# A two-layer hybrid decoder on eight cores: the order of the first loads, of the first block sums, and of a head's projections

## The chip, the cores and the metric

The kernel runs on the 8 cores of one Trainium2 chip, the same program on each core, with two sequences of the batch per core and nothing exchanged between cores. The time is the device time of the slowest core, in microseconds. TensorE is the matrix engine, ScalarE (ACT) does activations, VectorE (DVE) the other elementwise work, POOL (GpSimd) masks score tiles and issues the weight loads, and SP issues the loads and stores of activations.

## The reference

Sixteen meta tokens are put ahead of 2048 positions of width 1024; two layers follow, and a final norm. What a layer computes, cut to what matters:

```python
def hybrid_layer(h, ...):
    hn = rmsnorm(h, g_mix)
    z = hn @ w_in
    u, c_q, c_kv, k_rope, gate_a, gate_b = jnp.split(z, IN_OFFSETS, axis=-1)
    a = pool_mixer(u, pool_w, pool_scale)            # causal means over 2, 4, 8, 16 positions
    q = (rmsnorm(c_q, q_norm_g) @ w_uq)              # 16 heads of 64 + 32 (rotary)
    kv = (rmsnorm(c_kv, kv_norm_g) @ w_ukv)          # 16 heads of 64 key + 64 value
    b = mla_attention(q_nope, rope(q_rope), k_nope, rope(k_rope), v)   # causal softmax
    merged = sigmoid(gate_a) * (a @ w_pa) + sigmoid(gate_b) * (b @ w_pb)
    h = h + merged @ w_o
    hn = rmsnorm(h, g_ffn)
    return h + (silu(hn @ w_gate) * (hn @ w_up)) @ w_down
```

c_q (256 wide), c_kv (128) and k_rope (32) are called the latents below. All products are done in bfloat16 with float32 accumulation.

## The kernel before, in words

Activations lie transposed, channels on the 128 partitions and positions along the free axis. A sequence of 2064 positions is cut into 6 blocks of 344 (`BLK`, `NB`); a block of h is 8 chunks of 128 channels. The two blocks in work use the two halves of `h`, `nx` and `hn` in turn.

The program is written out in Python: every helper appends an instruction to the list of its engine, and waits are derived from the buffers that an instruction reads and writes (`Prog.op`, `Prog.dma`, `Prog._collect`). A buffer keeps its last writer and its readers; a writer waits for both, a reader for the writer. A DMA that is told to read a buffer is recorded as its reader. Each engine runs its list in the order in which it was written, so a waiting instruction holds all that stand behind it on its engine. Weight tiles come through three buffers `wb` (`wtile`, line 403, issued on POOL up to three tiles ahead) and the projection weights of attention through two buffers `wa` (`load_wa`, line 507, also on POOL).

**The first pipeline** is `first_alone` (line 1147): the latents of sequence 0, layer 0, with nothing beside them. `load_first` loads block 0 of x in four pieces of two chunks each. For each block: `squares` (ScalarE squares the 8 chunks into `nx`), `sums` (TensorE sums the squares with a matrix of ones, ScalarE makes the reciprocal root, VectorE's 8 norm instructions are put aside in a list), `lat_units` (four latent products z of 8 matmuls each, with copies out and squares on ScalarE, then the norm sums of c_q, `u[3]`, and of c_kv, `t`), and `normed` (writes out the norm instructions that were put aside, stores the normed block, starts the load of the block after next). The norm of block i+1 is written out after the fourth product of block i.

**The weave** (line 181) merges two lists of units of work by their estimated cost: attention of one sequence and layer is the main list, the token work (gates, merging, feed-forward) of another is the fill. There are four attentions. Beside the first one there is little fill: the latents of sequence 1 and the first pooling products. Beside the other three the fill is a whole layer of one sequence.

**Attention** (line 512) runs 16 heads one after another. A head has 41 score tiles (`per`): 4, 8, 12 and 16 tiles of 128 keys for four blocks of 512 queries, and one small tile for the last 16 queries. A step makes score tile j on TensorE, its exponential on ScalarE and, where it is on the diagonal, its mask on POOL, and multiplies tile j-5 with the values. Beside the tiles of head h, the keys, queries and values of head h+1 are made (`proj`, line 520): 13 units, 5 for keys (one matmul of 512 columns, one copy), 5 for queries (two matmuls, on VectorE one copy and one product with the rotary table), 3 for values (8 small matmuls, one copy). Every fourth head a reload of `wa` follows the last unit. In the first attention the copies for keys and values are made on VectorE too, in the others on ScalarE (`ev`). All of these, and the turns of finished output blocks and the latent products, take their PSUM bank from `dps` (line 428): two banks in the first attention (`deep`), three later. Score tiles have a ring of their own.

When a unit of `proj` is taken is said by two lines in the loop over steps (line 687), where `nxt` is the list of those still to do:

```python
                if nxt and j % 2 == 1:
                    units.append(nxt.pop(0))
```

Of the kernel before, what the change touches and what calls it, by code (L numbers as in the profile page):

```python
# [176 lines left out]
def mm_ns(n, cols):  # L177
    return n * (cols / 2.4 + 2.5)
# [32 lines left out]
def build_program():  # L211
# [9 lines left out]
    ident_d = dram("ident", [128, 128], F32, "ExternalInput")  # L221
# [5 lines left out]
    with ExitStack() as st:  # L227
        used = [0]

        def sbt(n, s, d):  # L230
            used[0] += int(np.prod(s[1:])) * (4 if d == F32 else 2)
            return st.enter_context(nc.sbuf_tensor("sb_" + n, s, d))

        rope = sbt("rope", [128, L], F32)
        ones = sbt("ones", [128, 128], BF16)
        ident = sbt("ident", [128, 128], BF16)
        meta = sbt("meta", [128, KC * NM], F32)
        smalls = sbt("smalls", [128, DEPTH * SM_N], F32)
        invc = sbt("invc", [128, 64], F32)
# [47 lines left out]
        P = Prog(nc)  # L287
# [4 lines left out]
        def ring(name, n):  # L292
            return [Buf("%s%d" % (name, i)) for i in range(n)]

        wbB, waB = ring("wb", 3), ring("wa", 2)
# [8 lines left out]
        hB = [[Buf("h%d_%d" % (b, c)) for c in range(KC)] for b in range(2)]  # L304
        hnB = [[Buf("hn%d_%d" % (b, c)) for c in range(KC)] for b in range(2)]
        nxB = [[Buf("nx%d_%d" % (b, c)) for c in range(KC)] for b in range(2)]
# [9 lines left out]
        cst = {k: Buf(k) for k in ["meta", "rope", "smalls", "invc", "ident", "ones", "poolw0", "poolw1"]}  # L316
# [70 lines left out]
        def DMA(eng, out, in_, sem, reads=(), writes=(), beside=None):  # L387
            return P.dma(eng, lambda e: e.dma_start(out=out, in_=in_), sem, reads, writes, beside)  # L388

        worder = [(0, TW), (0, TW), (3, TW)]  # L390
        for n in range(NS * DEPTH):
            l, s = n // NS, n % NS
# [10 lines left out]
        def wtile(idx, n, keep=0):  # L403

            t = wtaken[0]
            assert worder[t] == (idx, n), (t, worder[t], idx, n)
            wtaken[0] += 1
            while wissued[0] < min(len(worder), t - keep + 3):
                j = wissued[0]
                wissued[0] += 1  # L410
                i, (jx, jn) = j % 3, worder[j]
                DMA("pool", WB[i][:, :jn], wst[jx, :, :jn], wsem[i], (), [wbB[i]])
            return WB[t % 3], wbB[t % 3]
# [71 lines left out]
        def consts(*which):  # L485
            for k, t, d_ in [("smalls", smalls, smalls_d), ("rope", rope, rope_d), ("invc", invc, invc_d)]:
                if k in which:
                    DMA("sp", t[:], d_, P.new_dma_sem(), (), [cst[k]])

        def constants():  # L490
            load_wa(0, 0, 0)
            load_wa(0, 0, 1)
            for k, t, d_ in [("ident", ident, ident_d)]:
                DMA("pool", t[:], d_, P.new_dma_sem(), (), [cst[k]])
            for l in range(DEPTH):
                DMA("pool", poolw[:, l], poolw_d[l].rearrange("g c d -> c g d"), P.new_dma_sem(), (), [cst["poolw%d" % l]])

# [6 lines left out]
        def blks(t0, n):  # L504
            return range(t0 // BLK, (min(t0 + n, L) - 1) // BLK + 1)

        def load_wa(s, l, t):
            DMA("pool", WA[t % 2][:], wst[l * NT_LAYER + 1 + t // 2, :, t % 2 * 1536:(t % 2 + 1) * 1536], wasem[t % 2],
                (), [waB[t % 2]])


        def attention(s, l, ev):
# [52 lines left out]
            def next_wa(t):  # L565
                if t + 2 < 4:
                    load_wa(s, l, t + 2)
                elif (s, l) != (1, 1):
                    load_wa(1 - s, l + s, t - 2)
# [13 lines left out]
            per = len(tiles) // NH  # L583
# [61 lines left out]
            def turn(c, qb):  # L645
                q0, qn = QB[qb]
                r = (c * len(QB) + qb) % 2
                x = dps()
                if qn == 16:
                    MM1(PS[x][:, 0:16], bp[0:16, 16, :], ident[0:16, 0:16], True, True, [bpB[qb], cst["ident"]], [PSB[x]])  # L650
                else:
                    for u in range(4):
                        MM1(PS[x][:, u * 128:(u + 1) * 128], bp[:, qb * 4 + u, :], ident[:, :], True, True,
                            [bpB[qb], cst["ident"]] if u == 0 else (), [PSB[x]] if u == 0 else (), u == 3)
                ECPY(ev, bst[r][:, :qn], PS[x][:, :qn], [PSB[x]], [bstB[r]])
                DMA("sp", bS[sl, :, c, q0:q0 + qn], bst[r][:, :qn], bssem[r], [bstB[r]], [bSB[sl][qb][c]])

            def step(j):
                if j >= LA:
                    values(j - LA)  # L660
                if j < len(tiles):
                    score(j)
                for t in tq:
                    t[0] -= 1
                while tq and tq[0][0] <= 0:
                    turn(*tq.pop(0)[1:])

            nxt = []
            for j in range(len(tiles) + LA + 7):
                c = 0.0  # L670
                if j < len(tiles):
                    hd, qb, ki, first, lastt = tiles[j]
                    if j % per == 0:
                        assert not nxt
                        nxt = proj(hd + 1) if hd + 1 < NH else []
                    if ki is None:
                        c += 18 * 45.0
                    else:
                        d = max(0, ki * 128 - QB[qb][0])
                        c += mm_ns(1, 512 - d)  # L680
                if LA <= j < len(tiles) + LA:
                    hd, qb, ki, first, lastt = tiles[j - LA]
                    c += 17 * 45.0 if ki is None else 45.0 * (4 - max(0, ki - QB[qb][0] // 128))
                if j == len(tiles) - per // 2:
                    units.append((0.0, lambda: next_wa(NH // 4 - 1)))
                units.append((c, lambda j=j: step(j) if j < len(tiles) + LA else [turn(*t[1:]) for t in tq] + [tq.clear()]))
                if nxt and j % 2 == 1:
                    units.append(nxt.pop(0))
                if nxt and nxt[0][0] == 0.0:
                    units.append(nxt.pop(0))  # L690
# [31 lines left out]
        def meta_in():  # L722
            CPY(h[:, 0, :, 0:NM], meta[:, :].rearrange("p (c t) -> p c t", c=KC), [cst["meta"]], hB[0])

        def load_h(s, l, i, early=False):
            b = i % 2
            if l == 0:
                lo, hi = max(i * BLK, NM), (i + 1) * BLK
                xs = xT[s].rearrange("(c p) t -> p c t", p=128)
                pre = P._collect((), hB[b])  # L730
                if early:
                    meta_in()
                DMA("sp", h[:, b, :, lo - i * BLK:], xs[:, :, lo - NM:hi - NM], hsem[b], (), hB[b], pre if early else None)
            else:
                DMA("sp", h_t[:, b * KC * BLK:(b + 1) * KC * BLK], hS[s, i], hsem[b], [hSB[s][i]], hB[b])

        def load_first():
            xs = xT[0].rearrange("(c p) t -> p c t", p=128)
            for c in range(0, KC, 2):
                pre = P._collect((), hB[0][c:c + 2])  # L740
                CPY(h[:, 0, c:c + 2, 0:NM], meta[:, :].rearrange("p (c t) -> p c t", c=KC)[:, c:c + 2, :], [cst["meta"]],
                    hB[0][c:c + 2])
                DMA("sp", h[:, 0, c:c + 2, NM:], xs[:, c:c + 2, 0:BLK - NM], P.new_dma_sem(), (), hB[0][c:c + 2], pre)
# [403 lines left out]
        def first_alone():  # L1147
            wl = {}
            consts("smalls")
            load_first()  # L1150
            wl[0] = wtile(0, TW)
            load_h(0, 0, 1)
            consts("rope", "invc")
            constants()

            def squares(i):
                for m in range(KC):
                    square(i % 2, m)

            def sums(i):  # L1160
                put("n", norm_fin(i % 2, 0, SM_GMIX, nx, nxB))

            def normed(i):
                flush()
                store_hn(0, 0, i)
                if i + 2 < NB:
                    load_h(0, 0, i + 2)

            squares(0)
            sums(0)  # L1170
            normed(0)
            squares(1)
            for i in range(NB):
                if i + 1 < NB:
                    sums(i + 1)
                u, t = lat_units(0, 0, i, wl, "act")
                for c, f in u[:3] + u[4:]:
                    f()
                if i + 1 < NB:
                    normed(i + 1)  # L1180
                for c, f in u[3:4] + t:
                    f()
                flush()
                if i + 2 < NB:
                    squares(i + 2)
# [104 lines left out]
```

How the kernel before makes its waits and increments, by code:

```python
            def run(e, engine):  # L144
                for waits, fn, inc, dsi in self.ops[e]:
                    for (k, a, v) in waits:
                        engine.wait_ge(esem[a] if k == "e" else dsem[a], v)
                    if fn is None:
                        continue
                    ins = fn(engine)
                    if dsi is not None:
                        ins.then_inc(dsem[dsi], 16)
                    elif inc:
                        ins.then_inc(esem[e], 1)
```

## Time and profile before

| | |
|---|---|
| three runs | 4746.55, 4750.06, 5162.48 us, median 4750.06 |
| the profiled execution | 4746.01 us, slowest core's span 4744.5 us |
| spans of the 8 cores | 4728.3 to 4744.5 us |
| mean granted clock of TensorE, by core | 0.980 to 0.985 of full |
| TensorE matmuls busy | 4387.0 us (92%) |
| VectorE, ScalarE, POOL busy | 2179.5 (46%), 2314.2 (49%), 554.3 us (12%) |

All rows are of core 5, the slowest. Times in rows are microseconds from the start of the span; a busy time of TensorE is the union of its matmuls, which are pipelined. A row of the view by windows gives the stretch, its length, and then the busy time (and number of instructions) of TensorE's matmuls, of its weight loads, of VectorE, ScalarE and POOL, the granted clock of TensorE, the busy share of the DMA engines, and GB/s. A row of waits gives who waited, for whom, the sum, how often and the longest. A row of the view in order of time gives start, busy time, engine, source line, operation, output<-input, shapes, count, and the idle time before it with what ended it. Line numbers are mostly those of helpers (L342 is every matmul, L350 every activation, L356 and L353 two kinds of VectorE instruction, L377 a VectorE copy, L388 a DMA), so tiles tell more than lines.

In the page's forty slices of the span TensorE is busy 40% of the first 119 us, 70 to 80% until about 590 us, and 90% and more after that.

### The profile page before, as it was taken

Reading aid. Unit: us, or ns where it says so; the run is one execution under the profiler, and the core shown is the slowest. Engines: PE = TensorE matmul, PEld = TensorE weight load, DVE = VectorE, ACT = ScalarE, POOL = GpSimd, SP = SyncE. Lnnn points to the kernel's source line nnn. Section 1 sums busy time; section 2 is a strip of 40 time slices with the busy share of each in tenths; the row PEclk is TensorE's granted clock in tenths of the full one; section 3 lists DMA queues with packets and bytes.
Section 4 is the critical chain, followed back from the end, with each engine's and each line's share of the span. In section 5 each row is a group of like instructions: output and inputs, shape, how many; then the busy total and the mean of one; then the engine's idle time right before and its main releaser. Section 6 shows DMA issues by size and latency. Waiting matters only on the chain.

```text
span 4744.5 us, 110179 instructions; the slowest of 8 cores (4728.3 to 4744.5 us)
## 1 busy us (share of the span) xinstructions
PE 4387.0 (92%) x37800; PEld 2879.5 (61%) x37800; DVE 2179.5 (46%) x4532; ACT 2314.2 (49%) x5031; POOL 554.3 (12%) x1479
## 2 busy tenths in 40 slices
PE   4777799999999989999999999999999999999998
PEld 2444466666666656666666666666666666666665
DVE  3666544354354354454444444435435434444443
ACT  3677755455465465455455454545545543222221
POOL 0111111111111111111111111111111111000000
PEclk8899999999999999999999999999999999999999
DMA  6210255565555555564565455556455456586675
GB/s 151 75 50 26 57 94 98 104 139 97 103 136 93 97 133 97 98 143 91 108 138 91 96 127 95 98 103 138 88 100 124 80 100 154 109 157 129 133 138 100
DMA packets 153464, 508.47 MB, mean 107 GB/s; under 512 B 16480, under 2 KB 94432, under 8 KB 127200
## 3 DMA queue, kind: packets, MB, share of 16 engines
q0 software_dynamic: 56496, 348.45, 42.4%
q1 hardware_dynamic: 96432, 152.99, 10.2%
q8 instruction: 323, 5.29, 0.5%
q14 instruction: 213, 1.74, 0.1%
HBM read 782.31 MB, written 67.50 MB: 179 GB/s over the span
## 4 chain that ended last, share of the span: by engine, by line
PE 83%; DVE 6%; issue 4%; ACT 4%; DMA 2%; SPq 0%; DVEq 0%; POOL 0%; ACTq 0%; POOLq 0%
PE ps L342 83%; ACT sb_pt L350 1%; DVE sb_qh L377 1%; DMA sb_h<-xT 1%; DMA sb_bx<-bS 1%; DVE sb_nx L356 1%; ACT L350 1%; DVE sb_qh L353 1%; DVE sb_hn L356 1%; DVE sb_h L356 0%; ACT sb_nx L350 0%; DVE sb_act L363 0%; DVE sb_kh L377 0%; ACT sb_rstd L350 0%; ACT sb_sg L350 0%
## 5 line engine op out<-in xcount | busy, mean ns | idle before, releaser
L342 PE MATMUL ps<-sb_hn,sb_wb 128*128 128x344 bf16 x12288 | 1990.7, 310 | 60.8 <-DVE sb_sg L356 33.2
L350 ACT ACTIVATE sb_pt<-ps 128x512 bf16<-128x512 f32 (+4 forms) x2624 | 1296.7, 536 | 924.2 <-PE ps L342 912.8
L342 PEld LDWEIGHTS ps<-sb_hn,sb_wb 128*128 128x128 bf16 x12288 | 1188.6, 98 | 678.2 <-issue 89.1
L342 PE MATMUL ps<-sb_act,sb_wb 128*128 128x344 bf16 x6528 | 1033.1, 310 | 11.0 <-DVE sb_act L363 4.0
L342 PE MATMUL ps<-sb_qh,sb_kh 128*128 128x512 bf16 (+4 forms) x3648 | 897.1, 297 | 32.0 <-ACT sb_pt L350 28.5
L342 PEld LDWEIGHTS ps<-sb_act,sb_wb 128*128 128x128 bf16 x6528 | 632.4, 98 | 336.6 <-issue 22.2
L342 PEld LDWEIGHTS ps<-sb_vh,sb_pt 128*128 128x128 bf16 x9792 | 591.0, 97 | 258.5 <-issue 40.0
L342 PE MATMUL ps<-sb_vh,sb_pt 128*128 128x65 bf16 x9792 | 719.7, 194 | 12.3 <-DVE sb_rc L369 7.4
L384 POOL TENSOR_SCALAR_AFFINE_SELECT sb_pt<-sb_pt 128x128 bf16<-128x128 bf16 (+1 forms) x1088 | 345.7, 325 | 2257.6 <-ACT sb_pt L350 2091.2
L350 ACT ACTIVATE sb_sg<-ps 128x344 f32<-128x344 f32 x576 | 264.7, 459 | 591.6 <-PE ps L342 581.7
L356 DVE SCALAR_TENSOR_TENSOR sb_sg<-sb_sg,ps 128x344 f32<-128x344 f32 x528 | 269.8, 511 | 565.5 <-ACT sb_sg L350 541.0
L356 DVE SCALAR_TENSOR_TENSOR sb_h<-ps,sb_h 128x344 f32<-128x344 f32 x384 | 197.8, 515 | 686.8 <-PE ps L342 685.8
L388 POOL DMA_DIRECT2D sb_wb<-wst x368 | 198.1, 538 | 1891.3 <-PE ps L342 1876.8
L356 DVE SCALAR_TENSOR_TENSOR sb_eab<-sb_eab,ps 128x344 f32<-128x344 f32 x384 | 196.6, 512 | 454.5 <-PE ps L342 268.5
L353 DVE TENSOR_TENSOR sb_act<-sb_sg,ps 128x344 bf16<-128x344 f32 x528 | 270.5, 512 | 191.6 <-PE ps L342 167.4
L350 ACT ACTIVATE sb_eab<-ps 128x344 f32<-128x344 f32 x384 | 175.0, 458 | 358.2 <-PE ps L342 233.0
L350 ACT ACTIVATE sb_nx<-sb_h 128x344 bf16<-128x344 f32 x480 | 229.6, 489 | 211.9 <-DVE sb_h L356 189.7
L342 PEld LDWEIGHTS ps<-sb_qh,sb_kh 128*128 128x128 bf16 x3648 | 281.6, 97 | 69.7 <-issue 39.7
L342 PE MATMUL ps<-sb_bx,sb_wb 128*128 128x344 bf16 x1536 | 263.6, 316 | 13.6 <-DMA sb_bx<-bS 12.9
L377 DVE CAST sb_qh<-ps 64x512 bf16<-64x512 f32 (+1 forms) x320 | 184.1, 575 | 119.8 <-PE ps L342 118.2
L342 PEld LDWEIGHTS ps<-sb_bx,sb_wb 128*128 128x128 bf16 x1536 | 151.9, 100 | 96.6 <-issue 18.4
L353 DVE TENSOR_TENSOR sb_qh<-ps,sb_rope 64x512 bf16<-64x512 f32 (+1 forms) x320 | 189.1, 591 | 34.5 <-DVE sb_qh L377 1.4
(68 smaller groups left out, 2466.9 us busy)
## 6 DMA issues: line engine op xcount, KB each, us to landing
sb_wb<-wst POOLq DMA_DIRECT2D x176, 1024.0 KB, 8.4
sb_wb<-wst POOLq DMA_DIRECT2D x96, 896.0 KB, 8.1
sb_wb<-wst POOLq DMA_DIRECT2D x96, 704.0 KB, 7.2
sb_h<-xT SPq DMA_DIRECT2D x20, 1376.0 KB, 9.5
nS<-sb_nx SPq DMA_DIRECT2D x24, 688.0 KB, 4.5
sb_hn<-nS SPq DMA_DIRECT2D x24, 688.0 KB, 5.3
sb_bx<-bS SPq DMA_DIRECT2D x24, 688.0 KB, 12.8
hS<-sb_h SPq DMA_DIRECT2D x12, 1376.0 KB, 9.7
```

The lines of the kernel that those rows point to most:

```text
L342: return P.op("pe", lambda e: e.matmul(out, lhsT, rhs, start=start, stop=stop), reads, writes, inc)
L350: return P.op("act", lambda e: e.activation(out=out, in_=in_, func=func, **kw), reads, writes)
L353: return P.op("dve", lambda e: e.tensor_tensor(out=out, in0=in0, in1=in1, op=op), reads, writes)
L356: return P.op("dve", lambda e: e.scalar_tensor_tensor(out=out, in0=in0, scalar=scalar, in1=in1, op0=op0, op1=op1), reads, writes)
L377: return P.op("dve", lambda e: e.tensor_copy(out=out, in_=in_), reads, writes)
L384: return P.op("pool", lambda e: e.affine_select(out=ap, in_=ap, pattern=[[1, w]], compare_op=ALU.is_ge, fill=0.0, base=0, channel_multipli ...
L388: return P.dma(eng, lambda e: e.dma_start(out=out, in_=in_), sem, reads, writes, beside)
```

## The change

Four edits. In the first pipeline, POOL waits for the first piece of x before it issues the first weight tiles; the loads of the rotary table and the pooling counts are issued after the store of block 0 and the load of block 2; the projection weights, the identity and the pooling weights are issued after the norm of block 0, the first of them told to read `nxB[0]` and the identity told to read `nxB[1]`. The block sum of block i+1 is written out after the first two latent products of block i, no longer ahead of them. And the units of `proj` are taken when the head's steps have passed a share that grows with the units already taken: with 13 units the first at step 6 of 0 to 40 and the last at step 37.

```diff
@@ constants
         def constants():
-            load_wa(0, 0, 0)
+            load_wa(0, 0, 0, nxB[0])
             load_wa(0, 0, 1)
-            for k, t, d_ in [("ident", ident, ident_d)]:
-                DMA("pool", t[:], d_, P.new_dma_sem(), (), [cst[k]])
+            DMA("pool", ident[:], ident_d, P.new_dma_sem(), nxB[1], [cst["ident"]])
             for l in range(DEPTH):
                 DMA("pool", poolw[:, l], poolw_d[l].rearrange("g c d -> c g d"), P.new_dma_sem(), (), [cst["poolw%d" % l]])
@@ load_wa
-        def load_wa(s, l, t):
+        def load_wa(s, l, t, after=()):
             DMA("pool", WA[t % 2][:], wst[l * NT_LAYER + 1 + t // 2, :, t % 2 * 1536:(t % 2 + 1) * 1536], wasem[t % 2],
-                (), [waB[t % 2]])
+                after, [waB[t % 2]])
@@ attention
-                if nxt and j % 2 == 1:
+                if nxt and (j % per + 1) * 16 > (15 - len(nxt)) * per + per // 2:
                     units.append(nxt.pop(0))
                 if nxt and nxt[0][0] == 0.0:
                     units.append(nxt.pop(0))
@@ first_alone
             consts("smalls")
             load_first()
+            first = P._collect(hB[0][0:2], ())
+            P.ops["pool"].append((P._need("pool", {k: v for k, v in first.items() if k[0] == "d"}), None, False, None))
             wl[0] = wtile(0, TW)
             load_h(0, 0, 1)
-            consts("rope", "invc")
-            constants()
...
                 store_hn(0, 0, i)
                 if i + 2 < NB:
                     load_h(0, 0, i + 2)
+                if i == 0:
+                    consts("rope", "invc")
 
             squares(0)
             sums(0)
             normed(0)
+            constants()
             squares(1)
             for i in range(NB):
+                u, t = lat_units(0, 0, i, wl, "act")
+                for c, f in u[:2]:
+                    f()
                 if i + 1 < NB:
                     sums(i + 1)
-                u, t = lat_units(0, 0, i, wl, "act")
-                for c, f in u[:3] + u[4:]:
+                for c, f in u[2:3] + u[4:]:
                     f()
                 if i + 1 < NB:
                     normed(i + 1)
```

## Rows read from the trace of the kernel before

**Rows 1.** The chain that ended last: share of the span by engine.
```profile
PE 83%; DVE 6%; issue 4%; ACT 4%; DMA 2%; SPq 0%; DVEq 0%; POOL 0%; ACTq 0%; POOLq 0%
```

**Rows 2.** Windows: heads 1-14, head 15, one head's two parts, the later attentions.
```profile
171.53:584.36 412.83, 321.04 (x3798) 202.76 (x3799) 255.31 (x551) 298.36 (x671) 71.19 (x243) 0.96 0.17 45
584.36:604.40 20.04, 18.26 (x237) 12.21 (x238) 10.81 (x24) 18.52 (x43) 5.77 (x19) 1.00 0.20 41
315.86:336.21 20.35, 15.08 (x188) 9.39 (x189) 16.60 (x34) 12.70 (x30) 4.25 (x14) 1.00 0.11 38
336.21:344.28 8.07, 8.02 (x90) 5.04 (x87) 1.18 (x5) 7.97 (x18) 1.28 (x5) 1.00 0.63 190
620.00:3800.00 3180.00, 3051.33 (x26685) 2016.22 (x26684) 1432.76 (x2987) 1647.67 (x3579) 398.30 (x1046) 0.99 0.54 108
```

**Rows 3.** Waits of TensorE, 171.5 to 584.4 us: sum, times, longest.
```profile
PE ps L342 <- DVE sb_qh L353: 26.6, 33, 1.7
PE ps L342 <- ACT sb_pt L350: 11.0, 23, 1.7
PE ps L342 <- DVE sb_kh L377: 9.7, 12, 1.9
PE ps L342 <- DVE sb_vh L377: 9.5, 10, 2.4
PE ps L342 <- DVE sb_rc L369: 8.5, 9, 1.7
PE ps L342 <- DVE sb_bst L377: 8.0, 8, 1.5
```

**Rows 4.** VectorE's groups by line, same stretch: busy us, mean ns, idle before.
```profile
L353 DVE TENSOR_TENSOR sb_qh<-ps,sb_rope 64x512 bf16<-64x512 f32 (+1 forms) x70 | 41.4, 591 | 8.0 <-DVE sb_qh L377 0.9
L377 DVE CAST sb_kh<-ps 64x512 bf16<-64x512 f32 (+1 forms) x70 | 40.4, 577 | 47.9 <-PE ps L342 46.9
L377 DVE CAST sb_qh<-ps 64x512 bf16<-64x512 f32 (+1 forms) x70 | 40.2, 575 | 12.8 <-PE ps L342 12.3
...
L377 DVE CAST sb_vh<-ps 128x512 bf16<-128x512 f32 (+1 forms) x42 | 22.3, 530 | 9.0 <-PE ps L342 8.2
```

**Rows 5.** Order of time, the start and the first pipeline, pieces of it.
```profile
1.98 3.76 SPq L388 DMA_DIRECT2D sb_h<-xT  x5
...
37.67 0.87 ACT L350 ACTIVATE sb_nx<-sb_h 128x344 bf16<-128x344 f32 x2 [0.57 <-DMA sb_h<-xT]
...
42.63 3.99 DVE L356 SCALAR_TENSOR_TENSOR sb_nx<-sb_h,sb_smalls,sb_rstd 128x344 bf16<-128x344 f32 x8 [39.06 <-ACT sb_rstd L350]
44.62 3.15 ACT L350 ACTIVATE sb_nx<-sb_h 128x344 bf16<-128x344 f32 x8 [2.23 <-DMA sb_h<-xT]
...
47.91 2.45 PE L342 MATMUL ps<-sb_nx,sb_ones 128*128 128x344 bf16 x8 [6.66 <-ACT sb_nx L350]
...
56.91 3.97 DVE L356 SCALAR_TENSOR_TENSOR sb_nx<-sb_h,sb_smalls,sb_rstd 128x344 bf16<-128x344 f32 x8
...
116.55 7.16 PE L342 MATMUL ps<-sb_nx,sb_wb 128*128 128x344 bf16 x32 [3.70 <-DVE sb_nx L356]
```

**Rows 6.** DMA: first three weight tiles, identity, SP's queue at 14-26 us, 53-54 us.
```profile
1.55 1.73 POOL L388 DMA_DIRECT2D sb_wb<-wst  x3 [0.85 <-POOLq L212]
...
DMA to landing us min/median/max: 12.6/18.5/24.5
...
4.28 0.58 POOL L388 DMA_DIRECT2D sb_ident<-ident  x1
...
DMA to landing us min/median/max: 32.0/32.0/32.0
...
q1 hardware_dynamic: 258, 0.32, 12.4%
...
DMA packets 283, 0.39 MB, mean 389 GB/s; under 512 B 0, under 2 KB 283, under 8 KB 283
```

**Rows 7.** Waits of TensorE, 620 to 3800 us, the largest.
```profile
PE ps L342 <- ACT sb_pt L350: 33.3, 38, 3.6
```

## The prediction

> **What bounds the kernel now.** I read the chain of waits first: TensorE carries 83% of it [rows 1], so an edit pays only where TensorE is kept waiting or slow. Next the windows. From 620 to 3800 us TensorE is busy 3051 of 3180 us, full to 96%; but over heads 1 to 14 of the first attention (171.53 to 584.36 us) it is busy 321 of 412.8, ScalarE 298, VectorE 255 [rows 2]. No engine is full there, so it is the order of the work that bounds that stage. A head takes 412.8/14 = 29.5 us, while head 15, which has no projections beside it, takes 20.0. Within one head the loss has a place: tiles 0 to 23, where the old rule puts nearly all the projections, took 20.35 us with VectorE busy 16.6 (82%), and tiles 24 to 39 took 8.07 us, with ScalarE busy 7.97 and VectorE 1.2 [rows 2]. The waits of TensorE in these 14 heads say what it is: 26.6 + 9.7 + 9.5 + 8.0 = 53.8 us on VectorE's copies out of the two banks that projections, turns and latents share, 8.5 us on the reciprocals behind them in VectorE's order, and 11.0 us on exponentials [rows 3]. The start is the second place. The last piece of the first x block lands at 37.7 us, its normed block is ready at 42.63 + 8 x 0.56 = 47.1 us, the second at 56.91 + 4.5 = 61.4 us, and the last latent products begin at 116.55 us [rows 5].
>
> **Projections over all steps.** Nothing is added or removed: 13 units a head, which cost VectorE (41.4 + 40.4 + 40.2 + 22.3)/14 = 10.3 us a head [rows 4] of its 255.3/14 = 18.2. They came at every second of the first 26 tiles; they now come at tiles 6 to 37, one in 2.56. At the pace of a head without projections (8.07 us for the last 16 tiles, so 12.0 of head 15's 20.0 for the first 24 [rows 2]) they had 12.5 us of cover and get 9.0 + 7.1 = 16.1. So VectorE, at 82% where it bound, must do in this stretch 10.3 plus 78% of the other 7.9, 16.5 us; at the same 82% that is 20.1 us, and with 5 us for the other ten tiles a head takes 25.1: a gain of 4.4 x 14 = 61 us. It is close to the whole of the bank and reciprocal waits, 62.3 us [rows 3], which is the upper end. The low end comes from the spacing alone: 2.0 to 2.56 tiles, and banks are still only two, so a wait falls by no more than the 22% by which units come more rarely, 14 us. I take **42 us**, two thirds of the upper end, since tiles 24 to 39 hold ScalarE full [rows 2] and part of what TensorE no longer waits for on the banks it will wait for on an exponential: what is late next is ScalarE. The reload of a projection weight tile, which follows a head's last unit, comes 12 tiles (6 us) later; it is used four heads on, so it costs nothing. The last unit falls three tiles before the next head starts; the tiles it feeds are later still, so no score waits.
>
> The Trainium skill (Perfetto Trace Analysis, Identifying the Most-Contended Engine) says to take the engine with the highest occupancy first. By occupancy that is TensorE here, then ScalarE [rows 2], and this edit takes nothing from either; by that rule the part would give 0, the outcome of rival (a) below, and the waits on VectorE [rows 3] speak against it.
>
> In the other three attentions the rule is the same, but TensorE has other work: I cost the edit at **nothing**, covered by the fill of the weave. If that cover goes, a wait there is 33.3/38 = 0.9 us [rows 7]; the whole stretch has 129 idle us, and waits of the kind moved are too few for more than 15 us of gain. Bounds -15 and +10.
>
> **Loads.** x0 is four pieces, issued from 1.98 us on SP's queue [rows 5]; three 2 MB weight tiles start at 1.55 on POOL's. Beside them SP's queue moved 0.32 MB in 12 us (12.4% of the engines' time), where a block load alone moves 0.39 MB in a microsecond [rows 6]: that is why x0 lands at 37.7. Now POOL waits for the first piece. Its landing is at the earliest like that of the small first constants, near 4 us, at the latest like a whole block loaded alone, which lands in 9.6 us, at 11.6; I take 7.3, the start of a transfer being slow. By the time the weights' packets flow (about 1.7 us on) nearly 1.1 of 1.34 MB of x0 are in, and the rest at 0.03 MB/us lands by 11 to 17 us; I take 11. Then the same steps as before give the first normed block at 11 + 9.4 = **20.5 us** (before 47.1). The first weight tile is there: 7.3 + 12.6 = 19.9 [rows 6].
>
> But the second block does not follow. The identity's load is now told to read the buffer of block 1, before anything has written it. It waits for nothing itself, yet the squares of block 1 on ScalarE, which write that buffer, now wait until it lands, and it stands on POOL behind a wait for normed block 0 and behind two projection tiles. The three weight tiles land within 24.5 + 2.7 - 1.55 = 25.6 us of the gate, and the identity landed 4.3 + 32.0 - 27.2 = 9.1 us after them [rows 6]: 7.3 + 25.6 + 9.1 = **42.0 us**. The second x block comes at about the same time (in the kernel before its squares began at 44.62 [rows 5]), so little is lost by the wait itself. Queued behind the waiting SP and POOL instructions are rope, counts and pool weights: rope moves past a store and a block load, some 3.2 MB at 0.39 MB/us after 42 us, 50 us, and its first use is past 57; the pool weights are used after 500 us. They cost nothing.
>
> From 42.0: eight squares 3.3 us, the first latent eviction that frees the bank 0.9, the block sum 2.45 (its time at 47.91 [rows 5], TensorE at the lower clock), two latent units 2.45 + 1.13 (the last block's four took 7.16 = 2 x 2.45 + 2 x 1.13 [rows 5]), 0.6 for the copy ahead on VectorE, 4.5 of norm: 57.2 against 61.4, a gain of 4.2.
>
> **Sums between latent products.** Before, from the second normed block to the last one (61.4 to 116.55) four blocks took 13.8 each [rows 5]. Now two units at the lower clock 4.9, sum 1.2, two units 2.4, copy 0.55, norm 4.5: 13.55, a gain of 4 x 0.25 = 1. The part at the start is **5 us** in all. Ends: with x0 starved until the weights are in (31 us), block 0 is ready at 40.7, the identity lands at about 51 and the start loses 5; with x0 at 11 and x1 and the identity early it gains 13.
>
> **Sum.** 4746.0 (the profiled execution's own time; its span is 4744.5 and the median of the runs 4750.1, 4 above) - 42 - 5 + 0 = **4699 us**.
>
> **Rivals.** (a) *The stalls stay*: VectorE's work is unchanged and two banks are two banks, the latents' norms still come in bursts of eight; no more than the 14 us of spacing are gained, and the start gives nothing. For it: 78% to 82% of VectorE is reached in any dense stretch. Against: tiles 24 to 39 leave VectorE idle for 6.9 of 8.07 us [rows 2]. Time 4746 - 14 + 0 = 4732. (b) *All waits go*: TensorE's whole idle time in the stage, 412.8 - 321.0 = 91.8 us [rows 2], less nothing for ScalarE: 4746 - 92 - 5 = 4649. Against: ScalarE is at 298 of 412.8 and paces tiles 24 to 39. (c) *Slower*: in the later attentions, where key and value evictions run on ScalarE (four or more of a head's units now fall among the sixteen full-width exponentials), a held exponential stalls TensorE 0.9 us [rows 7]. It decides from one such wait more per head, 47 x 1.0 = 47 us, which eats the gain; at two it is 4746 - 47 + 83 = 4782. Against: a tile there has 1.6 us (3180 us over 48 heads of 41), three times ScalarE's pace. (d) *The start does not do what it says*: the order of loads only moves the wait to the identity: that is the -5 end, 4709 with the rest as forecast.
>
> **Chances.** Forecast 0.60 (with (d) inside it, own range 4676 to 4722), (a) 0.24, (b) 0.07, (c) 0.09. The range takes the forecast, most of (a) and the near side of (b): 4668 to 4740. A measurement of this kernel tells about 2% (95 us) from no change, so faster by over 2% needs below 4655: 0.05, most of (b). Slower by over 2% needs more than three extra waits in each later head: 0.02. Within 2%: 0.93.
>
> **What would show it.** Head length in the first attention near 26.5 us against 29.5, with the bank waits near 20 us; tiles 24 to 39 longer than 8.07, the earlier ones shorter; the first normed block near 20 us; ScalarE idle until about 42 us waiting for the identity's landing, not for x; the last latent products beginning near 111.5 us; 620 to 3800's stretch unchanged in length. I am wrong if heads stay above 28.5 us, if TensorE's waits on exponentials grow by as much as the others fall, or if the stretch after 620 changes by more than 15 us.

## The result, and the profile after

The changed kernel takes 4732.4 us (median of 6 runs, 4728.3 the lowest) against 4749.2 of the kernel before beside it: ratio 0.9966, 95% interval 0.9954 to 0.9977. It is faster by 17 us, inside the range and within 2%, but a third of the forecast: 4699 stood for 47 us. Of the profiled execution the slowest core is now core 3, with a span of 4729.6 us; the eight spans go from 4711.0 to 4729.6, against 4728.3 to 4744.5.

Where it went is read best by stage. The cuts are the starts of the small score tile that ends a head; each figure is the mean over the cores of one profiled execution.

| us | start and head 0 | heads 1-15 of attention 1 | attention 2 | attention 3 | attention 4 | rest | span |
|---|---|---|---|---|---|---|---|
| before | 169.8 | 430.7 | 1116.1 | 1120.9 | 1099.8 | 800.1 | 4737.3 |
| after | 169.7 | 392.5 | 1124.6 | 1130.6 | 1097.5 | 805.1 | 4719.9 |
| difference | 0 | -38.2 | +8.5 | +9.6 | -2.3 | +5.0 | -17.4 |

So the first attention gave nearly what was forecast, the start nothing, and 21 us went where I had costed the edit at nothing. Some runs of most kernels were in a slower state, with cores of a die at a lower granted clock: the times of the experiments below are medians of the other runs, and cores of a profiled execution that show a lower clock for a longer stretch are left out of its means.

**First attention, core 5.** Windows of heads 1 to 14 and head 15, the two parts of head 6 (the one that [rows 2] shows), and the later attentions, columns as in [rows 2]:

```profile
167.79:539.00 371.21, 308.53 (x3797) 196.55 (x3797) 256.44 (x551) 295.50 (x671) 75.68 (x242) 0.97 0.18 50
539.00:558.83 19.83, 18.01 (x236) 11.93 (x237) 10.81 (x24) 18.48 (x43) 5.78 (x19) 1.00 0.21 42
295.61:311.14 15.53, 12.70 (x166) 8.10 (x167) 10.39 (x23) 12.27 (x29) 4.48 (x15) 1.00 0.04 12
311.14:323.83 12.69, 9.63 (x112) 6.11 (x110) 7.47 (x17) 9.54 (x23) 1.69 (x6) 1.00 0.55 167
620.00:3800.00 3180.00, 3031.45 (x26648) 2008.85 (x26645) 1426.12 (x2977) 1648.16 (x3572) 394.70 (x1038) 0.99 0.55 107
```

A head takes 371.2/14 = 26.5 us instead of 29.5, with the same instructions on each engine. The first 24 tiles of head 6 take 15.5 instead of 20.35, the last 16 take 12.7 instead of 8.07, and VectorE now has 7.5 us of work in them instead of 1.2. Heads differ, and head 6 is an extreme one: on the mean of the 14 heads of core 5 the first part goes from 20.4 to 16.5 us and the second from 9.1 to 10.0, with VectorE busy 3.0 us before and 6.7 after. The last row is the one to stop at: in a window of the same 3180 us TensorE is busy 3031.5 instead of 3051.3, so 20 us more are idle. Waits of TensorE in heads 1 to 14 (sum, times, longest), to set beside [rows 3]:

```profile
PE ps L342 <- DVE sb_qh L353: 23.6, 26, 2.5
PE ps L342 <- ACT sb_pt L350: 6.5, 17, 1.3
...
PE ps L342 <- DVE sb_bst L377: 3.9, 9, 0.8
PE ps L342 <- DVE sb_rc L369: 3.4, 9, 1.0
PE ps L342 <- DVE sb_kh L377: 2.7, 7, 0.5
...
PE ps L342 <- DVE sb_vh L377: 1.5, 5, 0.4
```

The bank waits fell from 53.8 to 31.7 us, the reciprocals' from 8.5 to 3.4, and the exponentials' fell too, from 11.0 to 6.5.

**Later attentions.** The same view of core 5, 620 to 3800 us:

```profile
PE ps L342 <- DVE sb_sg L356: 56.2, 40, 3.7
...
PE ps L342 <- ACT sb_pt L350: 24.1, 36, 2.5
```

and of the kernel before:

```profile
PE ps L342 <- DVE sb_sg L356: 29.1, 22, 3.7
```

The wait on exponentials, the only one I had priced [rows 7], fell from 33.3 to 24.1. Another one, second in the same list and not in my prediction, nearly doubled. In the list of groups (busy, mean ns, idle before) of the slowest cores it is in the first line of all, after and then before:

```profile
L342 PE MATMUL ps<-sb_hn,sb_wb 128*128 128x344 bf16 x12288 | 1997.8, 311 | 101.2 <-DVE sb_sg L356 56.0
```

```profile
L342 PE MATMUL ps<-sb_hn,sb_wb 128*128 128x344 bf16 x12288 | 1990.7, 310 | 60.8 <-DVE sb_sg L356 33.2
```

**Start, core 5**, in order of time, beside [rows 5]:

```profile
12.06 0.87 ACT L350 ACTIVATE sb_nx<-sb_h 128x344 bf16<-128x344 f32 x2 [1.20 <-DMA sb_h<-xT]
...
17.01 3.99 DVE L356 SCALAR_TENSOR_TENSOR sb_nx<-sb_h,sb_smalls,sb_rstd 128x344 bf16<-128x344 f32 x8 [13.57 <-ACT sb_rstd L350]
...
44.61 3.15 ACT L350 ACTIVATE sb_nx<-sb_h 128x344 bf16<-128x344 f32 x8 [27.84 <-DMA sb_ident<-ident]
...
54.31 3.97 DVE L356 SCALAR_TENSOR_TENSOR sb_nx<-sb_h,sb_smalls,sb_rstd 128x344 bf16<-128x344 f32 x8
...
111.00 7.55 PE L342 MATMUL ps<-sb_nx,sb_wb 128*128 128x344 bf16 x32 [3.85 <-DVE sb_nx L356]
```

The first normed block is ready at 21.0 us (forecast 20.5), and then ScalarE waits 27.8 us for the identity. The second is ready at 54.31 + 3.97 = 58.3. In the kernel before the same two rows end at 46.6 and 60.9; the prediction's 47.1 and 61.4 count eight times 0.56 us where the rows show 3.99 and 3.97.

### The profile page after: what moved, and what is told of

The parts are those of the page before. It is cut to its first block, busy times and chain, and to the rows that moved or that the text cites. A ratio compares the mean times of both kernels' runs of the same rounds, so it can differ in the third digit from the quotient of the medians.

```text
span 4729.6 us, 110058 instructions; the slowest of 8 cores (4711.0 to 4729.6 us)
## 1 busy us (share of the span) xinstructions
PE 4378.3 (93%) x37800; PEld 2877.7 (61%) x37800; DVE 2180.1 (46%) x4532; ACT 2313.3 (49%) x5031; POOL 558.3 (12%) x1479
## 4 chain that ended last, share of the span: by engine, by line
PE 84%; DVE 6%; issue 4%; ACT 3%; DMA 3%; POOL 0%; SPq 0%; DVEq 0%; ACTq 0%; POOLq 0%
PE ps L342 84%; ACT sb_pt L350 1%; ACT L350 1%; DMA sb_bx<-bS 1%; DVE sb_qh L377 1%; DVE sb_qh L353 1%; DVE sb_h L356 1%; DVE sb_hn L356 1%; DMA sb_ident<-ident 0%; DVE sb_nx L356 0%; DVE sb_sg L356 0%; ACT sb_nx L350 0%; DMA sb_h<-xT 0%; DMA outT<-sb_h 0%; DVE sb_act L363 0%
```

## The experiments

The theory before them: the rule for the projections is worth -38 in the first attention and +18 in the other three, because of VectorE's held product in the feed-forward; the start is worth nothing because the identity holds block 1. The rivals: the loss late belongs to the start (loads moved) or to evictions on ScalarE (rival (c) of the prediction), and the start is held by x itself.

### Which edit did what

Three kernels take the edits apart. The first keeps only the edits of the start:

```diff
-                if nxt and (j % per + 1) * 16 > (15 - len(nxt)) * per + per // 2:
+                if nxt and j % 2 == 1:
```

> The start's edits alone (order of the loads, sums between latent products); projections at every second step as before. Theory: the 28 us that ScalarE waits for the identity and for x block 1 give back all that the earlier block 0 wins, and the steady pace wins 0.5 us a block, so the last latent products start at 116 us on average over the cores, as before: time 4745 to 4752 us. Rival (the start is worth what I forecast, 5 us, and the later attentions lose 20 for another reason): 4743 us. Rival (the start's edits cost something later through the phase in which loads stand): over 4755 us.

Measured: 4744.5 us, ratio 0.9991 (0.9968 to 1.0015), which tells it neither from no change nor from either of the first two forecasts. Its stages: 166.8, 431.9, 1115.9, 1121.1, 1099.4, 800.3. From the second stage on it is the kernel before, to 1.2 us, which is also how finely such a table can be read. The first stage is 3.0 us shorter, the mean span 1.8.

The second is the changed kernel with the new rule in the first attention alone:

```diff
+                if nxt and ((j % per + 1) * 16 > (15 - len(nxt)) * per + per // 2 if (s, l) == (0, 0) else j % 2 == 1):
```

> The change with the new rule for projections in the first attention only; the other three take them at every second step as before. Theory: the first attention keeps its 38 us, and the 15 us that attentions 2 and 3 lose come back, with the 5 us of the last stage's start perhaps too: 4712 to 4720 us, TensorE's waits on the gate products (sb_sg) back at 30 us from 55. Rival (the loss of attentions 2 and 3 is not the rule's but the price of an earlier start, phase or clock): 4732 us as the change.

Measured: 4704.4 us, from one run and so without a ratio; spans 4691.9 to 4702.7. It is 8 us below the range that was expected. Stages: 169.2, 392.1, 1114.9, 1120.9, 1100.2, 799.7: the gain is whole and the loss is gone. Against the first experiment the stage with head 0 is 2.4 us longer, so under the new rule head 0 takes back what the start gave. On core 5 it takes 27.2 us in the first experiment and 29.9 after the change. Its last 16 tiles, after and then in the first experiment:

```profile
153.37:167.79 14.42, 11.15 (x110) 6.64 (x108) 7.98 (x17) 8.51 (x19) 0.83 (x3) 0.76 0.50 148
```

```profile
159.31:167.57 8.26, 7.48 (x90) 4.77 (x87) 1.60 (x6) 7.99 (x19) 0.56 (x3) 1.00 0.74 189
```

The granted clock there is 0.76 instead of 1.00, while VectorE's work has grown from 1.6 to 8.0 us. No run separates the two, so how much of the 2.4 us is the clock stays open.

The third is the kernel before with the new rule everywhere but in the first attention:

```diff
+                if nxt and ((j % per + 1) * 16 > (15 - len(nxt)) * per + per // 2 if (s, l) != (0, 0) else j % 2 == 1):
```

> The kernel before with the new rule in attentions 2 to 4 only. Theory: slower by 15 to 25 us, 4765 to 4775 us, waits on sb_sg near 55 us against 30. Rival (the rule costs nothing there, the loss has another cause): 4749 us.

Measured: 4770.6 us, ratio 1.0048 (1.0025 to 1.0071), as expected; 1123.9, 1132.4, 1098.0, 806.3 in the last four stages, the loss alone, with the old start. The mean spans add up: -1.8 for the start, -38.5 for the first attention (second against first), +24.1 here, -16.2 in sum; -17.4 was measured. Waits of TensorE in it, core 3, 560 to 3900 us:

```profile
PE ps L342 <- DVE sb_sg L356: 57.2, 40, 3.6
PE ps L342 <- ACT sb_pt L350: 23.6, 38, 2.5
```

and in the second experiment, which has the old rule there:

```profile
PE ps L342 <- ACT sb_pt L350: 35.8, 43, 3.6
PE ps L342 <- DVE sb_sg L356: 28.7, 21, 3.7
```

Both rivals fall: the loss comes without the moved loads, and the waits on ScalarE shrink while it comes.

### The held product

One place of the changed kernel, core 3, in order of time:

```profile
1114.77 1.33 PE L342 MATMUL ps<-sb_hn,sb_wb 128*128 128x344 bf16 x8
1115.94 0.59 PE L342 MATMUL ps<-sb_cqn,sb_wa 128*128 128x512 bf16 x2
...
1116.25 0.46 ACT L350 ACTIVATE sb_sg<-ps 128x344 f32<-128x344 f32 x1 [0.57 <-PE ps L342]
1116.37 1.33 PE L342 MATMUL ps<-sb_hn,sb_wb 128*128 128x344 bf16 x8
...
1116.64 0.68 DVE L377 CAST sb_qh<-ps 64x512 bf16<-64x512 f32 x1 [1.32 <-PE ps L342]
...
1117.43 0.69 DVE L353 TENSOR_TENSOR sb_qh<-ps,sb_rope 64x512 bf16<-64x512 f32 x1
...
1118.15 0.51 DVE L356 SCALAR_TENSOR_TENSOR sb_sg<-sb_sg,ps 128x344 f32<-128x344 f32 x1
...
1118.77 0.51 DVE L353 TENSOR_TENSOR sb_act<-sb_sg,ps 128x344 bf16<-128x344 f32 x1
1118.92 1.33 PE L342 MATMUL ps<-sb_hn,sb_wb 128*128 128x344 bf16 x8 [1.22 <-DVE sb_sg L356]
```

A gate product of the feed-forward ends at 1116.1. ScalarE's activation of it is done by 1116.7, and VectorE's product with it, which frees the bank, could start then. But in the program that product is put aside (`held`, line 1020 of the kernel before) and is written out only when its bank or its result is next asked for. A query unit stands between gate and up product, so its two VectorE copies (0.68 and 0.69 us) were written out first, and the product comes at 1118.15. The ring has three banks here: gate, query, up. The next feed-forward product needs the gate's, and TensorE waits 1.22 us. The test writes the held products out ahead of a query unit, and nothing else:

```diff
+        def settle():
+            for b in list(held):
+                release(b)
...
                 def q_unit(i, t0, n):
+                    settle()
                     x = dps()
```

> The change, and one line more: before a query unit takes its bank, the product of the feed-forward gate that is still held back on VectorE is written out, so that it no longer stands behind the two query copies (1.4 us). Theory: the added waits of TensorE on sb_sg, 16 of about 1.2 us on each core, are from a query unit that falls between a gate product and its up product; with the order turned round they go, sb_sg waits fall from 55 to 30 to 38 us, and the time from 4732 to 4712 to 4718 us. Rival (the waits come from the sheer number of bank users in a stretch, or from ScalarE): sb_sg waits stay near 55 us or are replaced by as much waiting for the query copies, time 4728 to 4735 us.

Measured: spans of the six cores compared (0 to 5) 4662.5 to 4669.6, mean 4665.4 against 4719.9; the lowest time is 4685.3 us. Stages: 169.0, 392.0, 1108.4, 1114.2, 1077.1, 804.8. Waits of TensorE, core 0, 560 to 3900 us:

```profile
PE ps L342 <- DVE sb_sg L356: 21.7, 14, 3.5
...
PE ps L342 <- ACT sb_pt L350: 14.4, 27, 2.5
```

The sb_sg waits fell below the 30 to 38 us that were expected, and the line gives more than the loss it was to take back: 53 us in the three attentions. On core 3 the span without the matmuls' busy time falls from 351 to 300 us, and 33 of these 51 are the held product's waits (54.8 to 22.1 us from 560 to 3900), 11 the exponentials' (24.9 to 14.0).

The same line in the kernel before:

> The kernel before with the one line more of the run before it: the held-back gate product is written out ahead of a query unit. It tells whether the line undoes a loss of the new rule (theory: at every second step a query unit falls between a gate product and its up product less often, so the line is worth 5 to 10 us here, 4740 us) or mends a weakness that both rules have (rival: it is worth as much as on the change, 45 to 55 us, 4695 to 4700 us).

Measured: 4728.2 us, from one run; spans 4714.7 to 4726.5, mean 4720.8 against 4737.3. So it is worth 16 us with the old rule and 54 with the new one, whose waits it takes away. Neither forecast was right: it mends a weakness of both rules, but one three times as costly under the new one. Gate products that come directly behind a full query pair on VectorE are 55 before, 62 after, 62 in the third experiment, 55 in the second, and 28 to 30 wherever the line is. The waits grow by 16 (23 to 39 on core 3) while that count grows by 7: why the rest of them became long enough to stall is open.

### The start

First, the loads in the order of their need: one weight tile behind x0, the other two and the identity behind the norm of block 0, and the identity told to read nothing.

```diff
-            wl[0] = wtile(0, TW)
+            wl[0] = wtile(0, TW, 2)
...
             constants()
+            wissue(3)
             squares(1)
```

> The change, but the second and third weight tile are issued after the pooling weights and the identity no longer names the buffer of block 1. Theory: the squares of block 1 start as soon as x block 1 is in, near 18 us, its norm is done near 36 us instead of 61, and the whole first pipeline ends some 20 us earlier: 4708 to 4715 us. Rival (the later x blocks now fall behind the weights and the pipeline waits there): 4725 to 4732 us.

Measured: 4735.0 us, ratio 0.9967 (0.9946 to 0.9989), as the change itself and not the 20 us of the theory; but the first stage is 161.4 instead of 169.7 us on the six cores compared. On core 4, in order of time:

```profile
23.77 3.15 ACT L350 ACTIVATE sb_nx<-sb_h 128x344 bf16<-128x344 f32 x8 [7.62 <-DMA sb_h<-xT]
...
41.62 3.14 ACT L350 ACTIVATE sb_nx<-sb_h 128x344 bf16<-128x344 f32 x8 [7.80 <-DMA sb_h<-xT]
...
65.96 3.15 ACT L350 ACTIVATE sb_nx<-sb_h 128x344 bf16<-128x344 f32 x8 [12.94 <-DMA sb_h<-xT]
```

Block 1 starts at 23.8 instead of 46.5 on that core, and blocks 2 and 3 wait 7.8 and 12.9 us for x, with the same weight tiles now beside their loads. The starvation had only moved.

Second, the identity's false reading alone taken away:

```diff
-            DMA("pool", ident[:], ident_d, P.new_dma_sem(), nxB[1], [cst["ident"]])
+            DMA("pool", ident[:], ident_d, P.new_dma_sem(), (), [cst["ident"]])
```

> The change with one operand taken away: the identity's load no longer names the buffer of block 1. Theory: x block 1 itself lands at about 44 us behind the three weight tiles, so ScalarE waits for it nearly as long: squares of block 1 from 44 us instead of 45.5, time within 2 us of the change's 4728 to 4735 us. Rival (the wait on the identity is what holds the start): squares of block 1 from about 20 us and a time near 4710 us.

Measured: first stage 163.2 us on the six cores compared (0 to 5), 6.5 less than after; their mean span is 4712.1 us against 4719.9. Core 3:

```profile
39.98 3.15 ACT L350 ACTIVATE sb_nx<-sb_h 128x344 bf16<-128x344 f32 x8 [24.31 <-DMA sb_h<-xT]
```

With the wait gone the squares of block 1 still wait 24.3 us, for x1 now. On the mean of the eight cores they start at 38.6 us instead of 45.5: the wait for the identity costs 7 us. In the kernel of the first test, which differs from this one by the two weight tiles issued later, they start at 23.0: those two tiles cost 16.

Third, the loads spread over the first pipeline (on top of the kernel with the new rule in the first attention alone; the loads of the projection weights and the identity read no buffer any more): one weight tile behind the first piece of x, the projection weights and the identity behind the norm of block 2, the other weight tiles and the pooling weights behind that of block 4.

```diff
+                if i + 1 in (2, 4):
+                    P.ops["pool"].append((P._need("pool", {("e", "dve"): P.cnt["dve"]}), None, False, None))
+                    if i + 1 == 2:
+                        constants()
+                    else:
+                        wissue(3)
+                        pool_weights()
```

> The new rule in the first attention only, and the loads in the order of need all through: POOL issues one weight tile after the first piece of x, the projection weights and the identity after the norm of block 2, the other two weight tiles and the pooling weights after the norm of block 4. Theory: no x block waits behind weights any more, the blocks follow each other every 13.2 us from the first normed block at 20.5 us, the first attention starts 25 us earlier than in the change, and the time is 4700 - 25 = 4675 us, 4668 to 4685. Rival (x blocks are late for other reasons, or the projection weights are late at the first head): 4690 to 4705 us.

Measured: 4684.9 us (three runs, 4684.8 to 4700.1), ratio 0.9886 (0.9856 to 0.9916), at the upper edge of the theory's range; first stage 147.7 us, 22 less than before. Core 5:

```profile
24.05 3.15 ACT L350 ACTIVATE sb_nx<-sb_h 128x344 bf16<-128x344 f32 x8 [7.08 <-DMA sb_h<-xT]
...
34.33 3.15 ACT L350 ACTIVATE sb_nx<-sb_h 128x344 bf16<-128x344 f32 x8 [0.25 <-DVE sb_nx L356]
...
47.53 3.15 ACT L350 ACTIVATE sb_nx<-sb_h 128x344 bf16<-128x344 f32 x8 [1.07 <-DMA sb_h<-xT]
...
65.88 3.14 ACT L350 ACTIVATE sb_nx<-sb_h 128x344 bf16<-128x344 f32 x8 [6.99 <-DMA sb_h<-xT]
```

Blocks 1 to 3 now start at 24, 34 and 48 us; block 4 still waits 7.0 us for x.

### All together, and the last stage

The third kernel of the start with the held products written out, the new rule in the first attention and the old one in the later attentions:

> The version with the loads spread through the first pipeline and the new rule in the first attention only, with the same line more; the later attentions take a projection at every second step. If the line mends what both rules have, 4675 - 45 = 4630 us; if it only undoes the new rule's loss, 4665 to 4675 us.

Measured: 4675.4 us, ratio 0.9842 (0.9818 to 0.9865): the second of the two. The mean span falls by 12.0, from 4675.6 to 4663.6.

The same with the new rule everywhere:

> The same with the new rule in all four attentions. Its distance to the run before is what the new rule is worth in the later attentions once no query unit stands ahead of a held product. Theory (the new rule's loss there is this order on VectorE and nothing else): within 5 us of that run or faster, and 20 to 25 us faster than the change less its own 53, so 4635 to 4645 us. Rival (the rule has a cost of its own there): 10 us or more slower than the run before.

Measured: 4656.5 us, ratio 0.9798 (0.9769 to 0.9826), the best that was timed. It is 12 us above the range that was expected, but that range does not follow from its own terms: 4732 - 53 less 20 to 25 is 4654 to 4659. Mean span 4645.8 against 4663.6: the new rule in the later attentions, which costs 22.9 us (4719.9 against 4697.0) as the change has it, is worth 17.8 once the held product is out of its way.

The last stage is 5 us longer after the change. After, core 3, in order of time:

```profile
3922.15 0.32 SPq L388 DMA_DIRECT2D sb_h<-hS  x1
3922.62 13.31 SPq L388 DMA_DIRECT2D bS<-sb_bst  x4
...
3934.29 0.67 ACT L350 ACTIVATE sb_bst<-ps 128x512 bf16<-128x512 f32 x2 [11.49 <-DMA bS<-sb_bst]
...
3935.03 5.92 PE L342 MATMUL ps<-sb_hn,sb_wb 128*128 128x344 bf16 x24 [8.82 <-ACT sb_bst L350]
```

and before, the same place:

```profile
3940.39 0.32 SPq L388 DMA_DIRECT2D sb_h<-hS  x1
3940.86 8.63 SPq L388 DMA_DIRECT2D bS<-sb_bst  x4
...
3947.97 0.67 ACT L350 ACTIVATE sb_bst<-ps 128x512 bf16<-128x512 f32 x2 [5.07 <-DMA bS<-sb_bst]
...
3948.71 3.66 PE L342 MATMUL ps<-sb_hn,sb_wb 128*128 128x344 bf16 x24 [2.40 <-ACT sb_bst L350]
```

The last stores of attention output stand on SP's queue behind the load of a block of h, and the two buffers they leave from hold ScalarE, and so TensorE: 6.4 us on the mean of the eight cores, 1.6 before. It is no fixed price of the new rule: in the last two kernels above it is 3.1 us with either rule, and their last stages are 802.4 and 803.6 us. Four buffers in place of two:

```diff
-        bst = [sbt("bst%d" % i, [128, 512], BF16) for i in range(2)]
+        bst = [sbt("bst%d" % i, [128, 512], BF16) for i in range(4)]
...
-                r = (c * len(QB) + qb) % 2
+                r = (c * len(QB) + qb) % 4
```

> The change with four buffers for the turned attention blocks on their way to memory instead of two. Theory of the last stage's 5 us: ScalarE's last copies wait for a buffer whose store stands on SP's queue behind the load of an h block, and TensorE waits for ScalarE, 6.4 us on average over the cores against 1.6 before the change; with four buffers that wait is under 1.5 us on every core and the stage from the end of the last head to the end of the program takes 799 to 801 us on average against 805. Rival (the last stage is longer for another reason, clock or weights): 804 us or more. Time 4727 us, too near the change's 4732 to tell by time alone.

> The fastest version so far with the four store buffers added: 4652 us, within 2 us of 4657 less 5. If the wait only moves to another place it is 4657 us.

Measured: that wait of TensorE is gone from the last stage on every core, and on cores 0 to 3 the stage takes 801.4 us in the changed kernel (805.1 without) and 799.0 on top of the best one (803.3 without). Mean spans there are 4718.1 and 4641.0, against 4720.7 and 4645.8. No run of either can be compared on all cores, so there is no ratio; about 4 us is what the stage shows.

## Why the prediction was wrong in size

**Projections, first attention: right.** Forecast 42 us, measured 41.6 on core 5 for heads 1 to 14, and 38.2 on the mean of the cores with head 15; 26.5 us a head, as forecast. The place was right: the early tiles shorter, the late ones longer. The way there was less so. The cover was reckoned from head 6, whose late tiles (8.07 us, VectorE busy 1.2) are among the shortest, where the mean is 9.1 us and 3.0; and ScalarE, which was to be full there, is busy 8.6 of 10.0 us. The bank waits stopped at 31.7 us and not near 20, and I had TensorE wait for exponentials in their stead, which it does less. What made up for it is a term I did not have: the same 3797 matmuls are busy 308.5 us instead of 321.0, 12.5 of the 41.6. So the 42 was met in part by luck. The Trainium skill (Perfetto Trace Analysis, Identifying the Most-Contended Engine) says to optimize the engine with the highest occupancy first, and to judge TensorE's headroom by other measures than its matmul busy time. The 0 was my reading of it, that an edit which takes nothing from that engine gives nothing; the instructions of each engine are the same and 38 us went.

**Start: the steps right, the term too large.** The first normed block came at 21.0 for 20.5. The identity landed at 42.9 to 47.0 us on the eight cores (the squares of block 1 start then), mean 45.5, for 42.0: 3.5 us late, which is more than what is missing. These edits alone are worth 3 us there, and head 0 under the new rule is longer by nearly as much. I had also compared with core 5 alone, whose last latent products began latest of the eight before (116.55, mean 114.9; after, 112.9); that they begin at 111.0 on core 5, where 111.5 was forecast, is luck of that core. A term of 5 us needs all cores. What rival (d) feared for the start is close to what came.

**Later attentions: the step that failed.** "I cost the edit at nothing, covered by the fill of the weave", bounds -15 and +10. It cost 16 us in the three attentions, 5 more in the last stage and 23 in all between the kernels with and without it. I asked what a moved unit waits for and named the exponential, whose wait fell. I did not ask what stands on VectorE behind a moved query unit, though the wait on the held product was 29.1 us in the same list and nearly as large. The fill is what is hurt, not the cover. The time of rival (a), 4732, was met by another road: its stalls did not stay. That the time lies in the range is luck too, since the range was drawn wide enough to hold that rival for a mechanism that did not occur. Rival (c) had the place of the loss right and its mechanism wrong, VectorE for ScalarE, with 16 to 18 new waits in the 47 heads (core 3 and core 5) and not one or two in each. My own sign, that I am wrong if the stretch after 620 changes by more than 15 us, came true.

**The sum, corrected:** 0 at the start and head 0, -38.2, +8.5, +9.6, -2.3, +5.0 make -17.4 of mean span, against -16.8 between the medians.

## What to carry to other kernels

When units of work are spread more evenly beside another stream, cost them by what they are put in front of: for every in-order engine, list what of the other stream now stands behind them, above all an instruction that frees a bank and is written out late. Price every large wait in the list of the bottleneck engine, not the one that the edit suggests. A rule can be worth -18 or +23 us depending on one such order, so try it again once the order is mended. And where a load is moved ahead of others, ask which load it starves next.

## What the runs showed of the hardware

SP's transfers nearly stop while POOL's weight tiles are under way. After, core 3, SP's queue (q1: packets, MB, share) from 7 to 15 us (the weight tiles are issued from 7.6 to 9.3), and both queues (q0 is POOL's) from 15 to 23 and from 23 to 31 us:

```profile
q1 hardware_dynamic: 1099, 1.41, 83.7%
```

```profile
q0 software_dynamic: 163, 1.21, 87.2%
q1 hardware_dynamic: 185, 0.25, 17.3%
```

```profile
q0 software_dynamic: 170, 1.25, 85.7%
q1 hardware_dynamic: 170, 0.25, 14.3%
```

1.41 MB against 0.25. Beside each other the two queues move nearly the same number of packets, 163 to 185 and 170 to 170, but POOL's are some 7.4 KB each and SP's 1.4, so SP gets a sixth of the bytes. The kernel before shows the same from 14 to 26 us: 251 packets and 1.89 MB for POOL, 258 and 0.32 MB for SP. That is why moving two weight tiles moves block 1 by 16 us, and why the spread loads gave seven times what the edits of the start gave.

The cores, which run the same program, differ in when the squares of block 1 start by 2 us before the change (43.0 to 45.0) and by 4 after (42.9 to 47.0). And TensorE's busy time in a profile is no constant of the work: for the same matmuls it was 308.5 us after and 321.0 before, with fewer stalls between them. At the lower of the two granted levels they were busy for 17.5 us after and 27.1 before; if the same work takes half as long at the higher one, that is, by this estimate, 5 of the 12.5 us. The rest is not explained; the busy time is a union of records that overlap, so a part of it may lie in how it is counted.
